# One diffusion-trunk step on one core: kappa's transposes in another PSUM bank, and the product order of two 64-block joins

## The chip, the cores and the metric

The kernel runs on one core of one Trainium2 chip. The metric is the device time of one execution in microseconds (us), as the median of several runs. The core's engines work side by side and meet only at semaphores: TensorE (PE; its weight loads are listed as PEld), VectorE (DVE), ScalarE (ACT), GpSimd (POOL) and SyncE (SP), which issues most of the DMA transfers. TensorE writes only to PSUM, eight banks of 512 fp32 columns on 128 partitions; VectorE and ScalarE read it from there.

## The reference

One layer of a trunk is applied to 128 context tokens and to 256 latent tokens (three tiles of 128), in fp32. A projection feeds two groups of heads, Mamba-2 and RWKV-7, whose outputs go through `w_out`; a mixture of 32 experts follows. The change lies in the RWKV-7 group, which has 16 heads of 64 channels and a forward and a backward direction:

```python
def wkv7_scan(r, w, k, v, kk, a, s0):
    def step(s, inp):
        r_t, w_t, k_t, v_t, kk_t, a_t = inp
        sa = jnp.einsum('bhij,bhj->bhi', s, kk_t)
        s = s * w_t[:, :, None, :] - sa[..., None] * (kk_t * a_t)[:, :, None, :] + v_t[..., None] * k_t[:, :, None, :]
        return s, jnp.einsum('bhij,bhj->bhi', s, r_t)
    ...
mix = jnp.concatenate([ym, yr], axis=-1) @ w_out
```

## The kernel before

The recurrence is not run token by token. For a tile of 128 tokens it is a triangular system: Gram matrices of the scaled keys with each other and with the queries, the inverse of a unit triangular 128 x 128 matrix for each head and direction, and products of that inverse with the values and the incoming state. The work goes in eight **rounds** c = 0 to 7, each for a pair of heads (two heads on 2 x 64 partitions) and both directions d. Within a round there are three units s = 0, 1, 2, each with one token tile for each direction; unit s owns the PSUM banks 2s and 2s+1. Banks 6 and 7 are left over. The code of a round is written out by hand for each engine: `round_pe`, `round_act`, `round_dve`, in the same order for every round, and each engine runs its own list strictly in that order. There is no planner.

A round on TensorE (`round_pe`): the Gram products (`compact_grams`, `gram_pair`); four levels of the inverse on 32 x 32 blocks (`blocks_32`), then blocks of 32 joined to 64 (`pair_products`, `half_inverses`), then **blocks of 64 joined to 128**: for each unit four products of 64 x 64 x 64 (lines 675 to 680) whose result ScalarE copies to `w6` (line 849), and four more (lines 683 to 688) whose result VectorE copies into the inverse (line 1034). Direction 0 uses the array tile at rows 0, columns 64 in the first of the two and direction 1 the tile at rows 64, columns 0; in the second it is the other way round. After that come, written as small functions: `rhs(s)`, `u(s)`, `end_state(s)` and `y_out(s)`. `y_out(2)` is followed by the next round's Gram products; VectorE adds its result to y (lines 1055 and 1056).

Two further kinds of work are laid between these steps:

- **Auxiliary products** (`fill`, `prep_pe`, `tail_pe`), which prepare the next round's operands and finish the round before. They are numbered MEAN to BONUS and take turns in **bank 6**; each waits in `aux_free` until the one before has been read. The last three of a round are BE_T (four 128 x 128 transposes of beta, the scaled key of one kind, line 486), KAP_T (four of kappa, the other kind, the same line) and BONUS (line 490). ScalarE copies BE_T (line 788) and KAP_T (line 790) out of PSUM, each 512 columns wide; VectorE reads BONUS (line 949). In the end of a round the order on TensorE is y_out(1), BE_T, u(2), KAP_T, y_out(2), BONUS; on ScalarE it is the copies of y (line 871), of u(2) (line 858), of BE_T, of KAP_T. VectorE makes beta and kappa (lines 936 and 937).
- **Partial out products** (`partial_out`): up to eight 128 x 512 products with blocks of `w_out` for each round, accumulated in **bank 7** (line 623), read by ScalarE once in the middle of the round (line 836, semaphore `half_rd`).

The semaphores of the change: `aux_act` counts ScalarE's reads of auxiliary products, ten a round; `half_rd` its reads of bank 7; `aux_ps` tells it that an auxiliary product is in PSUM. Every fp32 product leaves two records on PE in the trace, a transpose one.

Of the kernel before, what the change touches and what calls it, by code (L numbers as in the profile page):

```python
# [106 lines left out]
def program(nc, a, out):  # L107
    ctx = ExitStack()
    with ctx:
# [3 lines left out]
        def sem(name):  # L113
            return ctx.enter_context(nc.semaphore(name))

        ps = ctx.enter_context(nc.psum_tensor("ps", [P, 8, 512], F32))
# [145 lines left out]
        half_rd = sem("partial_out_read")  # L262
# [57 lines left out]
        aux_act = sem("aux_read_by_act")  # L320
# [43 lines left out]
        def slot_of(n):  # L364
            return SLOTS[n] if n < R else 1 - (n - R) % 2
# [70 lines left out]
        MEAN, VAR, KSQ, W_UP, A_UP, V_T, G_UP, BE_T, KAP_T, BONUS = 0, 1, 2, 3, 5, 7, 8, 9, 10, 11  # L436

        def aux_bank(c, n, width):
            return ps[:, 6 + n % 2 if c < 0 or (c == 7 and n >= KSQ) else 6, 0:width]

        def aux_free(pe, c, n):

            if n == MEAN:
                pe.wait_ge(aux_dve, c * 2 + 2)
            elif n == VAR:
                pe.wait_ge(aux_dve, c * 2 + 3)
            elif c < 0:
                if n > KSQ:
                    pe.wait_ge(aux_act, c * 10 + (10 + n - 2))
            elif c == 7 and n == KSQ + 1:  # L450
                pe.wait_ge(half_rd, 8)
            else:
                pe.wait_ge(aux_act, c * 10 + (10 + n - 1))
            return aux_bank(c, n, T)
# [9 lines left out]
        def prep_pe(pe, c, n):  # L464

            o = aux_free(pe, c, n)
            if n == KSQ:
                pe.wait_ge(ksq_ok, c + 2)
                pe.matmul(o, bones[:, :], kroot, start=True, stop=True).then_inc(aux_ps, 1)
            elif n < V_T:  # L470
                if n == W_UP:
                    pe.wait_ge(up_loaded, c * 48 + 96)
                i, d = (n - W_UP) // 2, (n - W_UP) % 2
                pe.matmul(o, stw[64 * d:64 * d + 64, i, :], um_a[64 * d:64 * d + 64, 24 + i, :],  # L474
                          start=True, stop=True).then_inc(aux_ps, 1)
            elif n == V_T:
                pe.wait_ge(v_ok, c + 2)
                for j in range(NTILE):
                    mm = pe.transpose(o[:, P * j:P * j + P], v_c[:, P * j:P * j + P], ident[:, :])
                mm.then_inc(aux_ps, 1)  # L480
            elif n == G_UP:
                pe.matmul(o, stw[:, 2, :], um_a[:, 26, :], start=True, stop=True).then_inc(aux_ps, 1)
            elif n < BONUS:
                pe.wait_ge(ab_ok, c * 2 + (n - BE_T + 3))
                for i, (d, j) in enumerate(UNITS):
                    mm = pe.transpose(aux_bank(c, n, 4 * P)[:, P * i:P * i + P], (be, kap)[n - BE_T][:, d, j, :], ident[:, :])
                mm.then_inc(aux_ps, 1)
            else:
                pe.wait_ge(rb_ok, c + 2)
                pe.matmul(o, bones[:, :], rb, start=True, stop=True).then_inc(aux_ps, 1)  # L490

        def tail_pe(pe, c, n, p):

            o = aux_free(pe, c, n)
            src, done = ((y_c, yc_ok), (ysq_c, ysq_ok))[n % 2]
            pe.wait_ge(done, p + 1)
            pe.matmul(o, bones[:, :], src, start=True, stop=True).then_inc(aux_ps, 1)
# [98 lines left out]
        def partial_from(c):  # L596

            return 8 * c if c < 7 else 53

        def partial_at(c, i):  # L600

            places = {6: (0, 2, 3, 5, 6), 7: (0, 1, 3, 4, 6, 7)}.get(c, tuple(range(8)))
            return places.index(i) if i in places else None

        def mamba_block(eng, n):
            i = n % RING
            eng.wait_ge(w_in_slot[i], 16 * (sum(slot_of(n) == i for n in range(N_BLOCKS)) + n // RING + 1))

        def partial_out(pe, c, i):

            k = partial_at(c, i)
            if k is None:
                return
            n, last = partial_from(c) + k, partial_from(c + 1) - partial_from(c) - 1 if c < 7 else 5
            if k == 0 and c:
                pe.wait_ge(half_rd, c)
            mamba_block(pe, n)
            if c < 6:
                src = mixm[:, k, P * (c // 2):P * (c // 2) + P]
            else:  # L620
                pe.wait_ge(pair_ok, k + 2)
                src = um_a[:, k, 0:P]
            pe.matmul(ps[:, 7, :], src, mamba_w[n % RING], start=(k == 0), stop=(k == last)).then_inc(half_ps, 1)  # L623

        def round_pe(pe, c, b, prev, nxt):
# [16 lines left out]
            for l in range(1, 5):  # L642
                for s in range(3):
                    pe.wait_ge(x_ok, c * 15 + (3 * l - 3 + s + 1))
                    blocks_32(pe, s, 0, diag(s), xc[s]).then_inc(yl_ps, 1)
                partial_out(pe, c, 2 * l - 2)
                if l > 1:
                    fill({2: KSQ, 3: W_UP + 1, 4: A_UP + 1}[l])
                if l == 4:
                    gram_pair(pe, c, arr, 4)  # L650
                for s in range(3):
                    pe.wait_ge(yl_ok, c * 12 + (3 * l - 3 + s + 1))
                    if l > 1:
                        pe.wait_ge(xT_ok, c * 12 + (3 * l - 6 + s + 1))
                    blocks_32(pe, s, P, xcT[s], yc[s]).then_inc(zl_ps, 1)
                partial_out(pe, c, 2 * l - 1)
                if l in (2, 3):
                    fill({2: W_UP, 3: A_UP}[l])
                if l < 4:
                    gram_pair(pe, c, arr, l)  # L660
                if l == 1:
                    fill(VAR)
# [9 lines left out]
            fill(G_UP)  # L672
            for s in range(3):
                pe.wait_ge(inv_sb, c * 9 + (3 + s + 1))
                for d in range(2):
                    for h in range(2):
                        a, z = slice(64 * d, 64 * d + 64), slice(64 - 64 * d, 128 - 64 * d)
                        mm = pe.matmul(ps[z, 2 * s, P + 64 * h:P + 64 * h + 64], ax[s][a, h, P:P + 64], x6[s][a, h, :],
                                       start=True, stop=True, tile_position=(64 * d, 64 - 64 * d), skip_group_check=True)
                mm.then_inc(inv_ps, 1)  # L680
            for s in range(3):
                pe.wait_ge(inv_sb, c * 9 + (6 + s + 1))
                for d in range(2):
                    for h in range(2):
                        a, z = slice(64 * d, 64 * d + 64), slice(64 - 64 * d, 128 - 64 * d)
                        mm = pe.matmul(ps[a, 2 * s + 1, P + 64 * h:P + 64 * h + 64], w6[s][z, h, :], xT[s][z, h, d, z],
                                       start=True, stop=True, tile_position=(64 - 64 * d, 64 * d), skip_group_check=True)
                mm.then_inc(inv_ps, 1)
# [83 lines left out]
        def prep_act(act, c, b, n):  # L772

            aux_there(act, c, n)
            src = aux_bank(c, n, T)
            if n == KSQ:
                act.activation(kroot, src, ACT.Ln, bias=tiny[:, 0:1]).then_inc(aux_act, 1)
                return
            elif n < V_T:
                i, d = (n - W_UP) // 2, (n - W_UP) % 2  # L780
                bias = pv1[:, ds(c + (V1[("w0", "a0")[i]] + 8 * d + 1), 1)]
                ins = act.activation((sg, am)[i][:, d, :], src, ACT.Sigmoid, bias=bias)
            elif n == V_T:
                ins = act.activation(vtks[b].rearrange("p j t -> p (j t)"), src, ACT.Copy)
            elif n == G_UP:
                ins = act.activation(g_cs[b], src, ACT.Copy)
            elif n == BE_T:
                ins = act.activation(btks[b].rearrange("p i t -> p (i t)"), aux_bank(c, n, 4 * P), ACT.Copy)
            else:
                ins = act.activation(ktks[b].rearrange("p i t -> p (i t)"), aux_bank(c, n, 4 * P), ACT.Copy)  # L790
            ins.then_inc(aux_act, 1)
# [812 lines left out]
        def _(pe):  # L1604
# [277 lines left out]
            pe.wait_ge(aux_dve, 2)  # L1882
            pe.sem_inc(aux_ps, 2)
            round_pe(pe, 0, 0, False, True)
            for i in range(3):
                round_pe(pe, i * 2 + 1, 1, True, True)
                round_pe(pe, i * 2 + 2, 0, True, True)
# [936 lines left out]
```

## Time and profile before

| | before |
|---|---|
| time, median of 3 runs (lowest, highest) | 1142.96 us (1141.22, 1148.08) |
| span of the profiled execution, which is its own time here | 1147.3 us |
| busy, share of the span: PE / PEld / DVE / ACT / POOL | 94% / 59% / 52% / 30% / 11% |
| KAP_T (with BE_T, line 486): idle time of PE before it | 6.8 us |
| the joins to 128: L678 and L686, busy on PE | 10.9 us and 10.6 us |
| mean granted TensorE clock | 0.976 |

A row of the timeline merges the instructions of one line that follow one another: start, length from the first start to the last end, engine, line, operation, out<-in with the shapes, and their number; in brackets the idle time of the engine before it, and who ended it. The ends of matmuls are modelled, so that the next row can begin before the one above has ended. The granted clock is the share of 2.4 GHz that TensorE was allowed: 1.00, or 0.50 where it was held at 1.2 GHz.

### The profile page before, as it was taken

What the parts mean: (1) busy time and instruction counts of PE and PEld (TensorE: products, weight loads), DVE (VectorE), ACT (ScalarE), POOL (GpSimd) and SP (SyncE); (2) the same over time, 40 slices, a digit from 0 to 9 for tenths busy, and PEclk for the clock granted to TensorE, in tenths of its full rate; (3) what the DMA queues carried; (4) which work ended last, traced back from release to release, by engine and by line L of the source; (5) the groups of instructions that cost most, each with busy time, mean ns of one, the idle gap of its engine ahead of it and who ended that gap; (6) DMA issues with size and microseconds to landing.
All of it is one profiled execution on the core that took longest, in us unless ns stands there. A gap on an engine that the chain in (4) does not pass through costs nothing.

```text
span 1147.3 us, 34095 instructions
## 1 busy us (share of the span) xinstructions
PE 1077.9 (94%) x15276; PEld 681.3 (59%) x15276; DVE 602.1 (52%) x1353; ACT 342.8 (30%) x798; POOL 129.6 (11%) x185
## 2 busy tenths in 40 slices
PE   5999999999998999999999999879999999999995
PEld 4565447666655666675666666565675555545543
DVE  2364015788765657666576656523573343334346
ACT  4222112545432545353544544232330000000002
POOL 7000000121030303030221303000000000000002
PEclk9999999999998999989899998989999999999998
DMA  9955555654201211202021210134398999999884
GB/s 348 355 196 196 208 181 129 182 151 111 74 0 55 66 40 48 59 29 68 20 78 29 65 31 22 31 113 116 148 354 341 415 416 417 416 416 415 359 348 165
DMA packets 82352, 206.80 MB, mean 180 GB/s; under 512 B 12868, under 2 KB 21415, under 8 KB 77607
## 3 DMA queue, kind: packets, MB, share of 16 engines
q1 hardware_dynamic: 75476, 186.81, 44.7%
q10 hardware_dynamic: 5875, 14.80, 3.9%
q0 software_dynamic: 864, 3.15, 0.8%
q8 instruction: 113, 1.85, 0.7%
q14 instruction: 24, 0.20, 0.1%
HBM read 193.15 MB, written 11.58 MB: 178 GB/s over the span
## 4 chain that ended last, share of the span: by engine, by line
PE 91%; DVE 3%; issue 3%; ACT 1%; DMA 1%; ACTq 0%; SPq 0%; DVEq 0%; PEldq 0%
PE ps L1660 17%; PE ps L1240 10%; PE ps L1229 8%; PE ps L560 6%; PE ps L623 6%; PE ps L1260 5%; PE ps L1733 4%; PE ps L1913 3%; PE ps L542 2%; PE ps L1619 2%; PE ps L1814 2%; PE ps L474 2%; PE ps L592 2%; PE ps L699 1%; PE ps L550 1%
## 5 line engine op out<-in xcount | busy, mean ns | idle before, releaser
L1660 PE MATMUL ps<-hT,ring_a 128*128 128x384 f32 x624 | 209.3, 489 | 2.6 <-DVE hT L2353 1.6
L1660 PEld LDWEIGHTS ps<-hT,ring_a 128*128 128x128 f32 x624 | 115.9, 190 | 82.3 <-issue 7.0
L1229 PE MATMUL ps<-scratch,misc 128*128 128x128 f32 x864 | 99.6, 275 | 1.5 <-DVE misc L2777 1.5
L1229 PEld LDWEIGHTS ps<-scratch,misc 128*128 128x128 f32 x864 | 97.9, 192 | 3.1 <-issue 3.1
L1299 ACT ACTIVATE um_a<-ps 128x256 f32<-128x256 f32 x17 | 6.5, 384 | 271.8 <-PE ps L1240 271.8
L560 PEld LDWEIGHTS ps<-ring_a 32*32 32x32 f32 x6144 | 62.6, 106 | 39.9 <-issue 25.9
L2445 DVE SCALAR_TENSOR_TENSOR um_a<-ps,mum,um_a 128x252 f32<-128x252 f32 (+1 forms) x162 | 57.2, 409 | 49.9 <-ACT um_a L2111 48.8
L560 PE MATMUL ps<-ring_a 32*32 32x32 f32 x6144 | 71.3, 195 | 10.2 <-issue 9.9
L1240 PE MATMUL ps<-ring_a,um_a 128*64 128x512 f32 x288 | 63.4, 593 | 1.5 <-DVE um_a L1281 1.5
L1240 PE MATMUL ps<-misc,um_a 128*64 128x512 f32 x128 | 56.3, 592 | 1.4 <-DVE um_a L1281 1.4
L1293 DVE COPY um_a<-ps 128x256 f32<-128x256 f32 x17 | 7.2, 424 | 90.5 <-PE ps L1249 90.5
L623 PE MATMUL ps<-ring_a,mixm 128*128 128x512 f32 x96 | 54.0, 645 | 0.0
L1281 DVE COPY um_a<-ps 128x1024 f32<-128x1024 f32 x17 | 20.8, 1224 | 53.7 <-issue 49.8
L1004 DVE COPY_PREDICATED ring_a<-lvl,ps 128x128 f32<-128x128 int32 x96 | 26.6, 277 | 37.9 <-PE ps L560 37.7
L2111 ACT ACTIVATE um_a<-ps,mum 128x384 f32<-128x384 f32 x27 | 15.7, 581 | 102.5 <-PE ps L1660 102.5
L1240 PEld LDWEIGHTS ps<-ring_a,um_a 128*64 128x64 f32 x288 | 21.0, 137 | 42.0 <-issue 42.0
L1530 POOL TENSOR_SCALAR_AFFINE_SELECT mixm<-mixm 128x512 f32<-128x512 f32 x24 | 18.0, 775 | 231.6 <-DMA mixm<-decay_sum_rows 231.6
L1598 POOL DMA_INDIRECT um_a<-expert_rows,wdt x2 | 2.1, 1052 | 330.5 <-PE ps L1240 330.2
L976 DVE TENSOR_TENSOR ring_a<-ps,tri 128x512 f32<-128x512 f32 x48 | 30.6, 679 | 16.7 <-PE ps L542 16.7
L822 ACT ACTIVATE ring_a<-ps 128x128 f32<-128x128 f32 x96 | 26.4, 277 | 41.3 <-PE ps L560 40.2
L1260 PE MATMUL ps<-ring_a,um_a 128*64 128x512 f32 x144 | 32.9, 598 | 0.7 <-DVE um_a L1293 0.7
L1007 DVE STREAM_TRANSPOSE ring_a<-ring_a 128x128 f32<-128x128 f32 x96 | 29.9, 312 | 3.3
(457 smaller groups left out, 1977.4 us busy)
## 6 DMA issues: line engine op xcount, KB each, us to landing
ring_a<-in_w_ada SPq DMA_DIRECT2D x9, 2048.0 KB, 11.0
ring_a<-in_w_in SPq DMA_DIRECT2D x9, 2048.0 KB, 9.5
ring_a<-in_moe_w_gate SPq DMA_DIRECT2D x18, 1024.0 KB, 9.4
ring_a<-in_moe_w_up SPq DMA_DIRECT2D x18, 1024.0 KB, 11.5
ring_a<-in_moe_w_down SPq DMA_DIRECT2D x18, 1024.0 KB, 11.7
ring_a<-in_w_out SPq DMA_DIRECT2D x59, 256.0 KB, 2.9
misc<-in_moe_w_gate SPq DMA_DIRECT2D x16, 512.0 KB, 9.1
misc<-in_moe_w_up SPq DMA_DIRECT2D x16, 512.0 KB, 11.6
```

Source lines behind the costliest of these rows:

```text
L560: mm = pe.matmul(ps[r, 2 * s + 1, m:m + 32], lhs[r, h, d, :], rhs[r, h, d, :], start=True, stop=True, tile_position=(32 * q, 32 * q), skip ...
L623: pe.matmul(ps[:, 7, :], src, mamba_w[n % RING], start=(k == 0), stop=(k == last)).then_inc(half_ps, 1)
L976: ins = dve.tensor_tensor(gk[p][:, h].rearrange("p d a t -> p (d a t)"), src, tri[:, :, :].rearrange("p i t -> p (i t)"), ALU.mult)
L1004: dve.copy_predicated(xc[s], level_mask(l, False), ps[:, 2 * s + 1, P:2 * P].rearrange("p (h d q) -> p h d q", h=2, d=2)).then_inc(x_ok, 1)
L1007: dve.transpose(xcT[s].rearrange("p a b q -> p (a b q)"), xc[s].rearrange("p a b q -> p (a b q)")).then_inc(xT_ok, 1)
L1229: mm = pe.matmul(ps[:, k // 4, P * (k % 4):P * (k % 4) + P], h2[:, j, P * k:P * k + P], pick[:, j, :], start=(j == 0), stop=(j == NTILE - 1))
L1240: mm = pe.matmul(ps[h, 2 + b, :], xgT[:, b, k, h], gate_up_tile(b, x, k), start=(k == 0), stop=(k == KT - 1), tile_position=(0, CH * x), s ...
L1260: mm = pe.matmul(ps[h, 5 + c, :], hidT[:, b, k, h], wdn[b][x][:, k, BLK * c:BLK * c + BLK], start=(k == 0), stop=(k == 1), tile_position=( ...
L1660: mm = pe.matmul(ps[:, t % 4 if isinstance(t, int) else t, 0:T], slot(n)[:, k, P * c:P * c + P], hT[:, k, :], start=(k == 0), stop=(k == K ...
L1733: mm = pe.matmul(ps[:, i % 4, :], hT[:, k, P * j:P * j + P], slot(n)[:, k, :], start=(k == 0), stop=(k == KT - 1))
L1913: mm = pe.matmul(ps[:, 2 * j + c, :], um_a[:, k, P * j:P * j + P], wout_tile(k)[:, BLK * c:BLK * c + BLK], start=(k == first), stop=(k == ...
L2445: ins = dve.scalar_tensor_tensor(dst, src, mum[:, m, t:t + 1], dst, ALU.mult, ALU.add)
```

## The change

It has two parts.

First, KAP_T of rounds 0 to 6 goes to bank 7, where the partial out products of its round have been read by then. It waits for that read (`half_rd`) and no longer for the read of BE_T. BONUS, which stays in bank 6, now waits for the read of BE_T instead of that of KAP_T. The first partial out product of the next round additionally waits for the read of KAP_T, since it writes bank 7 again. The preparation ahead of round 0 (c = -1), which used both banks already, stays as it is.

Second, in the two joins of 64-blocks the loops over the head h and the direction d are exchanged: before, a unit's four products go direction 0, 0, 1, 1; after, 0, 1, 0, 1, so that the tile of the array changes with every product.

```diff
         def aux_bank(c, n, width):
-            return ps[:, 6 + n % 2 if c < 0 or (c == 7 and n >= KSQ) else 6, 0:width]
+            return ps[:, 6 + n % 2 if c < 0 or (c == 7 and n >= KSQ) else 7 if n == KAP_T else 6, 0:width]
@@ aux_free
             elif c == 7 and n == KSQ + 1:
                 pe.wait_ge(half_rd, 8)
+            elif n == KAP_T:
+                pe.wait_ge(half_rd, c + 1)
+            elif n == BONUS:
+                pe.wait_ge(aux_act, c * 10 + (10 + BE_T))
             else:
                 pe.wait_ge(aux_act, c * 10 + (10 + n - 1))
@@ partial_out
             if k == 0 and c:
                 pe.wait_ge(half_rd, c)
+                pe.wait_ge(aux_act, (c - 1) * 10 + (10 + KAP_T))
@@ round_pe
             for s in range(3):
                 pe.wait_ge(inv_sb, c * 9 + (3 + s + 1))
-                for d in range(2):
-                    for h in range(2):
+                for h in range(2):
+                    for d in range(2):
                         a, z = slice(64 * d, 64 * d + 64), slice(64 - 64 * d, 128 - 64 * d)
                         mm = pe.matmul(ps[z, 2 * s, P + 64 * h:P + 64 * h + 64], ax[s][a, h, P:P + 64], x6[s][a, h, :],
                                        start=True, stop=True, tile_position=(64 * d, 64 - 64 * d), skip_group_check=True)
                 mm.then_inc(inv_ps, 1)
             for s in range(3):
                 pe.wait_ge(inv_sb, c * 9 + (6 + s + 1))
-                for d in range(2):
-                    for h in range(2):
+                for h in range(2):
+                    for d in range(2):
                         a, z = slice(64 * d, 64 * d + 64), slice(64 - 64 * d, 128 - 64 * d)
                         mm = pe.matmul(ps[a, 2 * s + 1, P + 64 * h:P + 64 * h + 64], w6[s][z, h, :], xT[s][z, h, d, z],
```

The instructions keep their order and their number on every engine; what changes is what they wait for. On TensorE, the end of round 0 before, from KAP_T to the bonus (line 743 is the first part of y_out(2); `aux_read_by_act` is the name of `aux_act`, `alpha_beta_ready` tells of beta and kappa, `partial_out_read` is `half_rd`):

```order
L715 MATMUL ps<-ring_a 64x64 [waits rhs_ready]
L715 MATMUL ps<-ring_a 64x64 x7
L486 MATMUL ps<-ident,misc 128x128 [waits alpha_beta_ready,aux_read_by_act]
L486 MATMUL ps<-ident,misc 128x128 x3
L743 MATMUL ps<-ring_a,misc 64x128 [waits u_ready]
```

and the same place after (all lines stand four or five lower):

```order
L720 MATMUL ps<-ring_a 64x64 [waits rhs_ready]
L720 MATMUL ps<-ring_a 64x64 x7
L490 MATMUL ps<-ident,misc 128x128 [waits alpha_beta_ready,partial_out_read]
L490 MATMUL ps<-ident,misc 128x128 x3
L748 MATMUL ps<-ring_a,misc 64x128 [waits u_ready]
```

The transposes behind u(2) have exchanged their wait for ScalarE's read of bank 6 for one on its read of bank 7. On TensorE in round 1, the first partial out product and its neighbours before (line 560 is the blocks of 32, line 623 the partial out product, `block_in_slot_2` its weights):

```order
L560 MATMUL ps<-ring_a 32x32 [waits inverse_level_ready]
L560 MATMUL ps<-ring_a 32x32 x15
L623 MATMUL ps<-ring_a,mixm 128x512 [waits block_in_slot_2,partial_out_read]
L560 MATMUL ps<-ring_a 32x32 [waits level_y_ready]
L560 MATMUL ps<-ring_a 32x32 x15
```

and after:

```order
L564 MATMUL ps<-ring_a 32x32 [waits inverse_level_ready]
L564 MATMUL ps<-ring_a 32x32 x15
L628 MATMUL ps<-ring_a,mixm 128x512 [waits block_in_slot_2,aux_read_by_act,partial_out_read]
L564 MATMUL ps<-ring_a 32x32 [waits level_y_ready]
L564 MATMUL ps<-ring_a 32x32 x15
```

The first of a round's partial out products has one wait more, on ScalarE's read of kappa's transposes.

## Rows read from the trace of the kernel before

**Rows 1.** Page, part 4: the chain that ended last, shares by engine

```profile
PE 91%; DVE 3%; issue 3%; ACT 1%; DMA 1%; ACTq 0%; SPq 0%; DVEq 0%; PEldq 0%
```

**Rows 2.** PE timeline, end of round 0: start us, length us, what [idle <-releaser]

```profile
404.93 0.46 PE L706 MATMUL ps<-pair,misc 64*64 64x64 f32 x16
...
406.35 0.66 PE L486 MATMUL ps<-ident,misc 128*128 128x128 f32 x4
406.93 0.69 PE L715 MATMUL ps<-ring_a 128*64 128x64 f32 x16
408.59 0.66 PE L486 MATMUL ps<-ident,misc 128*128 128x128 f32 x4 [0.97 <-ACT scratch L788]
409.17 0.66 PE L743 MATMUL ps<-ring_a,misc 128*64 128x128 f32 x8
...
410.20 0.65 PE L753 MATMUL ps<-misc,pair 64*64 64x128 f32 x8
410.78 0.91 PE L490 MATMUL ps<-misc,bones 128*128 128x384 f32 x2
411.62 0.41 PE L514 MATMUL ps<-scratch,misc 64*32 64x64 f32 x32
```

**Rows 3.** ACT timeline, the same stretch

```profile
407.66 0.39 ACT L858 ACTIVATE ring_a<-ps 128x256 f32<-128x256 f32 x1 [0.37 <-PE ps L715]
407.94 0.59 ACT L788 ACTIVATE scratch<-ps 128x512 f32<-128x512 f32 x1
409.28 0.60 ACT L790 ACTIVATE scratch<-ps 128x512 f32<-128x512 f32 x1 [0.75 <-PE ps L486]
```

**Rows 4.** DVE timeline, the same stretch

```profile
404.79 0.95 DVE L937 TENSOR_TENSOR misc<-misc 128x768 f32<-128x768 f32 x1
410.90 0.29 DVE L1055 TENSOR_TENSOR hT<-hT,ps 128x128 f32<-128x128 f32 x1 [5.16 <-PE ps L753]
```

**Rows 5.** Line L486 on PE, whole span, who ended its waits: us, times

```profile
  ACT scratch L788: 3.9, 4
  ACT misc L788: 2.9, 3
```

**Rows 6.** Timeline of all engines, round 1, around the two products

```profile
447.34 0.96 PE L678 MATMUL ps<-ring_a 64*64 64x64 f32 x24
...
447.98 0.64 ACT L849 ACTIVATE ring_a<-ps 128x128 f32<-128x128 f32 x3
...
448.31 0.96 PE L686 MATMUL ps<-ring_a 64*64 64x64 f32 x24
...
448.82 0.91 DVE L1034 COPY ring_a<-ps 64x128 f32<-64x128 f32 x3 [0.70 <-PE ps L686]
```

**Rows 7.** Timeline of all engines, round 2, around the two products

```profile
497.92 1.60 PE L678 MATMUL ps<-ring_a 64*64 64x64 f32 x24
...
498.03 0.49 ACT L786 ACTIVATE misc<-ps 128x384 f32<-128x384 f32 x1 [0.62 <-PE ps L482]
...
498.68 0.28 ACT L849 ACTIVATE ring_a<-ps 128x128 f32<-128x128 f32 x1 [0.16 <-PE ps L678]
...
499.31 1.54 PE L686 MATMUL ps<-ring_a 64*64 64x64 f32 x24
...
500.04 0.91 DVE L1034 COPY ring_a<-ps 64x128 f32<-64x128 f32 x3 [2.63 <-PE ps L686]
```

**Rows 8.** Line L678: shortest/median/longest record in ns

```profile
L678 PE MATMUL ps<-ring_a x192: 213/311/366, 395.9 to 761.1; 64*64 64x64 f32 x192
```

**Rows 9.** Line L753: the same columns

```profile
L753 PE MATMUL ps<-misc,pair x64: 269/269/321, 403.3 to 721.7; 64*64 64x128 f32 x64
```

**Rows 10.** Busy time by stretch; PE clock is third from last

```profile
396.00:399.00 3.00, 3.00 (x56) 2.88 (x58) 1.10 (x4) 2.72 (x8) 1.51 (x4) 0.53 0.22 66
447.00:450.00 3.00, 2.80 (x66) 2.19 (x64) 2.24 (x5) 2.96 (x9) 2.67 (x5) 1.00 0.24 68
498.00:501.00 3.00, 3.00 (x52) 2.88 (x54) 0.90 (x4) 2.49 (x7) 1.05 (x4) 0.50 0.24 66
```

## The prediction

> **What bounds the kernel now.** I read the chain of waits first: 91% of the span is TensorE's own work [rows 1], so a change counts for what it takes off TensorE's line, and for little on any other engine. Then I read the timeline where the change acts, the end of a round. In round 0, TensorE makes the transposes of beta (L486, 406.35), the products u(2) (L715, 406.93), and then stands still for 0.97 us before the transposes of kappa (L486, 408.59); behind them are queued the products of y_out(2) (L743 to L753) and the bonus (L490) [rows 2]. ScalarE shows why: it must first copy u(2) (L858), then beta's bank (L788, done at 407.94 + 0.59 = 408.53), and only then is bank 6 free [rows 3]. The totals say that this is no single case: L486 was held by L788 seven times, 3.9 + 2.9 = 6.8 us, 0.97 us each [rows 5], once in each round that prepares a next one. VectorE meanwhile waits 5.16 us for y_out(2) [rows 4], and the next round's first products (L514) start right behind the bonus [rows 2]. So TensorE alone sets the end of a round, and that wait is on the line.
>
> **Part one: kappa's transposes go to bank 7.** Removed is the wait for L788. In its place stand three waits, each long met: on the copy of the partial out products (made in the middle of the round), on beta's copy for the bonus (408.53 against 410.78), and, for the first partial out product of the next round, on kappa's copy (L790, done at 409.88 today [rows 3], before the next round begins at 411.62 [rows 2]). No instruction is added, on no engine.
> The new place of the transposes: u(2) has 16 records, two for each of its 8 products; it is 0.69 us long, of which about 0.22 us is the last record running out, so its last start is at 406.93 + 0.47 = 407.40. From the last start of one group to the first of the next went 0.20 us here (beta's transposes last start at 406.35 + 0.66 - 0.27 = 406.74, u(2) begins at 406.93). So kappa's begin at 407.60, if kappa is there: VectorE has it at 404.79 + 0.95 = 405.74 [rows 4], 1.86 us earlier. Their cost, 0.58 us from start to the next group's start (408.59 to 409.17), stays, and ends at 408.18. y_out(2) needs the copy of u(2) besides, done at 407.66 + 0.39 = 408.05, and 0.06 us for the signal (408.53 to 408.59): 408.11. The later of the two is 408.18, against 409.17. Gain 0.99 us a round, **7 x 0.99 = 6.9 us**. What was idle time becomes the transposes' cover: ScalarE copies u(2) and beta while TensorE transposes kappa. The next to be late would be y_out(2) itself, which then waits for nothing. Behind it all of y_out(2), the bonus, VectorE's additions (L1055, which ended their wait on L753) and the next round's L514 move by the same 0.99 us; ScalarE copies kappa at 408.53 instead of 409.28 and is free by 409.13.
>
> **Part two: the order of the products at L678 and L686.** Four products per unit, 24 a round on two diagonal tiles of the array; before, two in a row use one tile (A A B B), now they alternate (A B A B). Count and size stay. How fast the new order runs, no row of before shows for just these tiles, so I take neighbours. At full clock L678 takes 0.96 us for 12 products [rows 6]; less a last record of 0.21 [rows 8], over 11 steps: 0.068 us a product of 64 columns. Alternating order on two diagonal tiles is what L753 does: (0.65 - 0.27) / 3 = 0.127 us for 128 columns [rows 2, 9], 0.063 for 64. So A A B B already runs within 0.005 us of an alternating pair. Four tiles in turn (L706) do better: (0.46 - 0.21) / 7 = 0.036 us [rows 2], which bounds the gain from above. Transposes, one record of 128 columns after another on the whole array, bound it from below: (0.66 - 0.27) / 3 = 0.13 us a record [rows 2], so 0.13 us for a product's two records of 64 columns if nothing overlapped.
> I take the nearest row, L753, and with it a gain of 24 x 0.005 = 0.1 us a round at most; on the path still less, since ScalarE's copies of the three units (L849, 0.64 us together [rows 6]) lie between the two groups. **I count 0.**
> L753 alternates row groups within one bank and still takes 0.127 us for its two records, where one after the other would take 0.26 us. The Trainium skill (TensorEngine Tiling (Array Packing), Gotcha 1: PSUM Pressure) says that "Different row tiles cannot access same PSUM bank simultaneously". By that rule the alternation would buy serial products, and the sum would be the slow rival's below; the trace speaks against it.
>
> **The sum.** The profiled execution is 1147.3 us long, 4.3 us over the median of 1142.96 and near the slowest run (1148.08). Against it: 1147.3 - 6.9 - 0 = 1140.4. Against the median: 1142.96 - 6.9 = **1136.0 us**, 0.6% less.
>
> **The rivals.**
> *A, the alternation pays too.* For it: L706 shows that the array takes 64 x 64 products at 0.036 us. Against: L753, two tiles in turn, has no such pace. Worth: in round 2, at half clock (1.2 of 2.4 GHz) [rows 10], VectorE's copies (L1034) begin at 500.04, and TensorE is still at L678 until L686 begins at 499.31 [rows 7]. With half the time at L678, the first L849 is bound by G_UP's copy (L786, done at 498.52) instead of 498.68, and L686 begins at 498.52 + 0.28 + 0.06 = 498.86, 0.45 us earlier; a product takes (1.54 - 0.31) / 11 = 0.11 us there [rows 7, 8], and its own first four at half of that give 4 x 0.05 = 0.2 more: 0.65 us. At full clock the copies L849 already follow without such a wait, and only the last, 4 x 0.032 = 0.13 us, is left. Of the eight rounds five were at half clock there, as in the first and last of the three rows shown, and three at full, as in the second [rows 10]: 5 x 0.65 + 3 x 0.13 = 3.6 us. Time 1136.0 - 3.6 = 1132.4 us.
> Of this rival the Trainium skill (TensorE: Matmul & The Clock Gate, Part 3, The mechanism) has the rule: a weight load overlaps running products only where its row group is another. By that rule A A B B would load half of its weights in the open, and rival A would hold; that A A B B is no slower than L753 speaks against it.
> *B, the clock takes part of it back.* At these products the granted clock is 0.50 to 0.53 in five rounds and 1.00 in three [rows 10]; which rounds fall low may change as all rounds shift. L678's start to L1034's takes 448.82 - 447.34 = 1.48 us at full and 500.04 - 497.92 = 2.12 at half clock [rows 6, 7]; 3.0 us at half clock hold at most 1.5 us of work at full. Were all three good rounds to go low: at most 4.5 us, time 1140.5 us. The same may go the other way: five rounds at full clock are 5 x 0.64 = 3.2 us less.
> *C, slower than before: the alternating tiles run one after the other.* They write one bank. The price: 0.13 instead of 0.068 us a product, 24 x 0.062 = 1.5 us a round at full clock and 3.0 at half, 3 x 1.5 + 5 x 3.0 = 19.5 us, less 6.9: 1155.6 us. From 6.9 / (8 x 24) = 0.036 us more a product it eats the whole gain. L753 speaks against it, as above.
> *D, the wait moves to VectorE*: kappa's transposes would wait for L937 and now hold up y_out(2). It is 1.86 us early, and would have to be that late before a microsecond is lost.
>
> **How the numbers follow.** Forecast 0.68, A 0.18, B 0.10, C with D 0.04. The three runs lie from 1.7 us under to 5.1 us over their median, so each case has some 2 to 3 us of its own. The range: from A's 1132.4 less 1.9, 1130.5, to B's 1140.5 with 1 us on top, 1141.5; outside are C and the tails of A and the forecast, under 2 in 10. A measurement of this kernel can tell about 1% from no change, so the bounds are 1131.5 and 1154.4 us. Faster by over 1%: 0.4 of A's 0.18 and about 0.1 of the forecast's 0.68, 0.14. Slower by over 1%: 0.03, C. Within 1%: 0.83.
>
> **What would show it.** Part one: at the end of seven rounds kappa's transposes follow u(2) within about 0.2 us, without a wait for ScalarE's copy of beta; y_out(2) starts 1.0 us earlier after u(2) began (1.25 us instead of 2.24), and the next round's L514 follows the bonus as before. If TensorE's idle time appears ahead of y_out(2) or at L514 instead, part one is wrong. Part two: the 24 records of L678 and L686 at full clock keep about 0.96 us; 0.6 us would be rival A, 1.6 or more rival C. Where the span falls by more than the seven waits and these records are unchanged, the granted clock in the eight stretches has moved.

## The result and the profile after

| | before | changed |
|---|---|---|
| time, median of 20 runs each (lowest, highest) | 1145.09 us (1140.33, 1151.82) | 1137.78 us (1132.62, 1144.25) |
| ratio changed / before, 95% interval | | 0.9927 (0.9910 to 0.9944) |
| span of the profiled execution (its time) | 1147.3 us | 1142.5 us (1144.25 us) |
| idle time of PE before KAP_T, rounds 0 to 6 | 6.8 us | 0 |
| mean granted TensorE clock, of the profile / of the runs | 0.976 / 0.978 (the runs of before beside the experiments) | 0.973 / 0.979 |

The kernel is 0.73% faster by the ratio, 8.4 us of 1145.09, with an interval from 6.4 to 10.3 us; the two medians are 7.3 us apart. The forecast was 1136.0 us, 0.6% less, in a range of 1130.5 to 1141.5. It started from the median of three runs, 1142.96 us; over 20 runs the kernel before has 1145.09, from which the same 6.9 us give 1138.2.

The chain of waits in the page after is TensorE's own work as much as in [rows 1]:

```profile
PE 91%; DVE 4%; issue 3%; ACT 1%; DMA 1%; DVEq 0%; ACTq 0%; SPq 0%; PEldq 0%
```

The end of round 0 on TensorE, the place of [rows 2] (every line of the code now stands four or five lower: L490 are the transposes, L720 is u(2), L748 to L758 y_out(2), L494 the bonus, L518 the next round):

```profile
411.43 0.66 PE L490 MATMUL ps<-ident,misc 128*128 128x128 f32 x4
412.02 0.69 PE L720 MATMUL ps<-ring_a 128*64 128x64 f32 x16
412.63 0.66 PE L490 MATMUL ps<-ident,misc 128*128 128x128 f32 x4
413.22 0.66 PE L748 MATMUL ps<-ring_a,misc 128*64 128x128 f32 x8
...
414.25 0.65 PE L758 MATMUL ps<-misc,pair 64*64 64x128 f32 x8
414.83 0.91 PE L494 MATMUL ps<-misc,bones 128*128 128x384 f32 x2
415.67 0.41 PE L518 MATMUL ps<-scratch,misc 64*32 64x64 f32 x32
```

ScalarE beside it, the place of [rows 3], and VectorE's additions, that of [rows 4]:

```profile
412.75 0.38 ACT L863 ACTIVATE ring_a<-ps 128x256 f32<-128x256 f32 x1 [0.38 <-PE ps L720]
413.03 0.59 ACT L793 ACTIVATE scratch<-ps 128x512 f32<-128x512 f32 x1
413.51 0.60 ACT L795 ACTIVATE scratch<-ps 128x512 f32<-128x512 f32 x1
```

```profile
414.95 0.29 DVE L1060 TENSOR_TENSOR hT<-hT,ps 128x128 f32<-128x128 f32 x1 [4.12 <-PE ps L758]
```

No row on TensorE has an idle time in brackets any more. Kappa's transposes begin 0.61 us after u(2) instead of 1.66, before ScalarE begins its copies of u(2) and beta; y_out(2) follows 1.20 us after u(2) began instead of 2.24; the next round begins 4.24 us after beta's transposes instead of 5.27. ScalarE makes its two copies of 512 columns back to back. VectorE's wait, 5.16 us before, is 4.12. All seven rounds look so: 1.20 or 1.21 us from beta's transposes to kappa's, against 2.24 or 2.25.

The two products of the second part, in a round at full clock (round 2) and in one at half clock (round 3), the places of [rows 6] and [rows 7]:

```profile
500.00 0.91 PE L683 MATMUL ps<-ring_a 64*64 64x64 f32 x24
...
500.96 0.91 PE L691 MATMUL ps<-ring_a 64*64 64x64 f32 x24
...
501.46 1.84 DVE L1039 COPY ring_a<-ps 64x128 f32<-64x128 f32 x6 [1.31 <-PE ps L691]
```

```profile
551.38 1.55 PE L683 MATMUL ps<-ring_a 64*64 64x64 f32 x24
...
552.72 1.49 PE L691 MATMUL ps<-ring_a 64*64 64x64 f32 x24
...
553.41 1.21 DVE L1039 COPY ring_a<-ps 64x128 f32<-64x128 f32 x4 [3.42 <-PE ps L691]
```

0.91 us instead of 0.96 at full clock, 1.55 and 1.49 instead of 1.60 and 1.54 at half. From the first product to VectorE's copies it is 1.46 us instead of 1.48, and 2.03 instead of 2.12. The new order saves the tail of one record, not a part of the pace: the 24 records at full clock start over 0.74 us before and over 0.70 after, and in the middle of the group eight records fit into 0.40 us in either order. The first row is the kernel before (window 447.82:447.83), the second the changed one (500.35:500.36); a row holds the records that run in its window:

```profile
447.61 0.40 PE L678 MATMUL ps<-ring_a 64*64 64x64 f32 x8
500.17 0.40 PE L683 MATMUL ps<-ring_a 64*64 64x64 f32 x8
```

In both, the starts come in pairs by then, 0.004 to 0.007 us apart, and a pair follows the one before it after 0.058 us.

### The profile page after: what moved, and what is told of

It is laid out like the page before. It is cut to its first block, busy times and chain, and to the rows that moved or that the text cites. A ratio compares the mean times of both kernels' runs of the same rounds, so it can differ in the third digit from the quotient of the medians.

```text
span 1142.5 us, 34097 instructions
## 1 busy us (share of the span) xinstructions
PE 1080.6 (95%) x15276; PEld 683.4 (60%) x15276; DVE 601.5 (53%) x1353; ACT 341.9 (30%) x798; POOL 129.4 (11%) x185
## 4 chain that ended last, share of the span: by engine, by line
PE 91%; DVE 4%; issue 3%; ACT 1%; DMA 1%; DVEq 0%; ACTq 0%; SPq 0%; PEldq 0%
PE ps L1665 17%; PE ps L1245 10%; PE ps L1234 8%; PE ps L564 6%; PE ps L628 6%; PE ps L1265 5%; PE ps L1738 4%; PE ps L1918 3%; PE ps L546 2%; PE ps L1624 2%; PE ps L1819 2%; PE ps L478 2%; PE ps L596 2%; PE ps L463 1%; PE ps L704 1%
```

## The experiments

Ratios are against runs of the kernel before, made beside each experiment on the same chip. The theory: the wait for ScalarE's copy of beta was on the line that sets the time, it was the whole effect, and the order of the products matters little. The rivals are those of the prediction.

**Part one alone.** The order of the products is put back in both joins:

```diff
-                for h in range(2):
-                    for d in range(2):
+                for d in range(2):
+                    for h in range(2):
```

> Part one alone: kappa's transposes in bank 7 with the new waits, the products at L678 and L686 in the old order. My theory (the wait for ScalarE's copy of beta was the whole effect): the seven waits of 0.97 us go, 6.9 us off the time of before, ratio 0.994, and the records of the two joins keep 0.74 us from first to last start at full clock. The rival (the new order carries a good part): only about half of the whole change, ratio 0.996 to 0.997.

Ratio 0.9926 (0.9899 to 0.9953), as much as the whole change. In its profile line L490 has no waits:

```profile
L490 PE MATMUL ps<-ident,misc x64: 272/273/329, 349.3 to 708.2; 128*128 128x128 f32 x64
its engine sat idle before it (us, times) until:
who waited for it (us, times):
```

**Part two alone.** The loops are exchanged as in the changed kernel, but kappa's transposes stay in bank 6 with the old waits.

> Part two alone: directions alternate in the two joins, kappa's transposes stay in bank 6 behind ScalarE's copy of beta. My theory: the products already ran at the pace of alternating tiles, 0.058 us each at full clock; only the last record of a group comes 0.05 us sooner, 6 groups a round, mostly hidden behind ScalarE's copies: 0 to 1 us, ratio 0.999 to 1.000, and the seven waits of 0.97 us stand as before. Rival A (alternating tiles halve the pace): 3.6 us, ratio 0.997, and 12 products take 0.4 us instead of 0.74.

Ratio 1.0006 (0.9979 to 1.0033): no difference that can be measured. The waits are the old ones, and the joins are those of the changed kernel; the first two rows are the waits before L486 (us in total, times), the last two the products in round 2 at full clock:

```profile
  ACT scratch L788: 3.9, 4
  ACT misc L788: 2.9, 3
```

```profile
500.03 0.92 PE L678 MATMUL ps<-ring_a 64*64 64x64 f32 x24
500.99 0.92 PE L686 MATMUL ps<-ring_a 64*64 64x64 f32 x24
```

Rival A's 0.997 lies just outside the interval; what excludes it more clearly is the second fence, 0.92 us where the prediction gave 0.6 for it.

**The bank without the gain of the wait.** The changed kernel, in which kappa's transposes in bank 7 wait for beta's copy again:

```diff
             elif n == KAP_T:
                 pe.wait_ge(half_rd, c + 1)
+                pe.wait_ge(aux_act, c * 10 + (10 + BE_T))
```

> The changed kernel with the one wait put back: kappa's transposes go to bank 7 and still wait for ScalarE's copy of beta. My theory (the wait is the cost, the bank is only what allows it to go): the 0.97 us of idle time before kappa's transposes come back in all seven rounds and the time returns to that of before, ratio 0.999 to 1.000. The rival (writing a bank that nobody reads at that moment is itself the gain): ratio stays near 0.993 to 0.995.

Ratio 1.0004 (0.9979 to 1.0028): the gain is gone. TensorE's timeline at the end of round 0 and the total of the waits before the transposes (L491 here; the profile calls the one who ended them "issue"):

```profile
411.29 0.63 PE L491 MATMUL ps<-ident,misc 128*128 128x128 f32 x4 [1.02 <-issue]
```

```profile
  issue: 7.1, 7
```

So it is the wait that costs, and the bank is only what lets it go.

**ScalarE's copy made longer, before and after.** In rounds 0 to 6 ScalarE copies beta's bank twice, the first time into a tile that nobody reads; once in the kernel before, once in the changed one:

```diff
             elif n == BE_T:
+                if c >= 0:
+                    act.activation(extra[:, :], aux_bank(c, n, 4 * P), ACT.Copy)
                 ins = act.activation(btks[b].rearrange("p i t -> p (i t)"), aux_bank(c, n, 4 * P), ACT.Copy)
```

> The kernel before, in which ScalarE copies beta's bank twice in each of rounds 0 to 6, the first time into a tile that nobody reads; one more copy of 512 columns, 0.59 us long, 0.48 us behind the next one. My theory (ScalarE's copy stands on the line of the round's end): the wait before kappa's transposes grows from 0.97 to about 1.45 us in each of the seven rounds, 3.4 us more in all, ratio 1.003. The rival (the end of a round has slack behind that wait): ratio 1.000.

Ratio 1.0039 (1.0008 to 1.0070). The waits before L487, the transposes there, are 10.2 us in total instead of 6.8:

```profile
  ACT scratch L791: 5.8, 4
  ACT misc L791: 4.4, 3
```

3.4 us more, 0.49 a round, as expected, and the time follows (4.5 us, of an interval of 0.9 to 8.0).

> The changed kernel with the same second copy of beta's bank. My theory: the copies now lie beside kappa's transposes and y_out(2); the bonus needs beta's copy only 1.2 us later than it is done, and ScalarE's next work on the line waits for the next round's products. So nothing is lost: no wait before kappa's transposes, y_out(2) at the same 1.20 us after u(2), ratio against before as the changed kernel's, 0.993. The rival (ScalarE is still on the line): 3.4 us more than the changed kernel, ratio 0.996.

Ratio 0.9923 (0.9897 to 0.9950), that of the changed kernel. Its timeline at the end of round 0, rows of TensorE and ScalarE:

```profile
410.93 0.69 PE L721 MATMUL ps<-ring_a 128*64 128x64 f32 x16
...
411.55 0.66 PE L491 MATMUL ps<-ident,misc 128*128 128x128 f32 x4
411.66 0.38 ACT L866 ACTIVATE ring_a<-ps 128x256 f32<-128x256 f32 x1 [0.38 <-PE ps L721]
411.94 0.59 ACT L795 ACTIVATE extra<-ps 128x512 f32<-128x512 f32 x1
...
412.13 0.66 PE L749 MATMUL ps<-ring_a,misc 128*64 128x128 f32 x8
412.42 0.61 ACT L796 ACTIVATE scratch<-ps 128x512 f32<-128x512 f32 x1
```

y_out(2) (L749) still begins 1.20 us after u(2) (L721), before beta's second copy has even begun. The same copy of ScalarE cost 0.49 us a round on the line before, and no cost of it can be seen now (3.4 us more, a ratio of 0.996, lies outside the interval). Together the two kernels show both halves of the step: what the wait was made of, and that it has cover now.

**Six products in a row on one tile.** This asks why the order did not matter. In both joins direction 0 of all three units goes first, then direction 1 (the first join shown; the units' signals come with direction 1):

```diff
-            for s in range(3):
-                pe.wait_ge(inv_sb, c * 9 + (3 + s + 1))
-                for h in range(2):
-                    for d in range(2):
+            for d in range(2):
+                for s in range(3):
+                    if d == 0:
+                        pe.wait_ge(inv_sb, c * 9 + (3 + s + 1))
+                    for h in range(2):
```

> The changed kernel with the opposite order in both joins: direction 0 of all three units first, six products in a row on one tile of the array, then direction 1, six in a row on the other; the semaphores of the units come only at the end. If the pace of 0.058 us a product at full clock is not set by how the two tiles alternate, the 24 records keep 0.70 to 0.75 us from first to last start where they need not wait for ScalarE. If the two tiles run at once and the queue merely looked past two products before, six in a row on one tile cost 0.107 us or more a product, and the 24 records take 1.2 us or more at full clock. The time is worse in either case, since the first unit's result comes with the last one's: 0.3 to 0.6 us later in each join, 5 to 10 us in all, ratio against before 0.997 to 1.002.

Ratio 1.0106 (1.0064 to 1.0149). The joins in a round at full clock (round 4) and in one at half (round 3):

```profile
612.71 1.43 PE L684 MATMUL ps<-ring_a 64*64 64x64 f32 x24
...
614.04 1.43 PE L694 MATMUL ps<-ring_a 64*64 64x64 f32 x24
```

```profile
560.66 2.45 PE L684 MATMUL ps<-ring_a 64*64 64x64 f32 x24
562.91 2.40 PE L694 MATMUL ps<-ring_a 64*64 64x64 f32 x24
```

Counted as in the prediction, six in a row take (1.43 - 0.22) / 11 = 0.110 us a product; two in a row, before, 0.068, by [rows 6, 8]; alternating, now, (0.91 - 0.21) / 11 = 0.064. This count spreads the slow first step and the tail over all products. The records themselves say it more sharply. Where one tile works alone (window 613.75:613.76), four of them take the time of the eight above:

```profile
613.57 0.39 PE L684 MATMUL ps<-ring_a 64*64 64x64 f32 x4
```

A tile alone starts a record every 0.058 us, 0.117 us a product of two records; with both tiles at work two records start in that time. So the two tiles do work at the same time, in the old order already: two products in a row on one tile are not enough to lose that, six are. The array's gain from alternating was there before the change. How far TensorE looks ahead between two and six wasn't tried, but this trace hints at it: at the hand-over the starts are in pairs again for some 0.2 us, from 0.52 us after the first one, when by count nine of the first tile's twelve records have started. The second tile seems to begin while three records, one and a half products, are still ahead of it; the trace doesn't name the tile of a record, so this is argued.

The kernel is 12 us slower than before, where 3 us faster to 2 us slower was expected, and its clock is lower too, 0.963 in the mean of its runs against 0.978. By the straight line of the next paragraph 14 us of time go with that difference of clock; at equal clock this kernel would lie 6 to 7 us above the changed one, within the 5 to 10 us expected for the order. Why the clock is lower wasn't taken apart.

**The granted clock.** The runs of the kernel before spread over 12 to 17 us on one chip, and the clock goes with them: over 57 of them, beside the experiments so far and the kernels with six and fourteen products below, the correlation of time and mean granted clock is -0.87. A straight line, with one slope for all kernels of these series and for the 20 runs of the result, and a level of its own for each kernel, gives 0.95 us less for each 0.001 more of clock. To see whether TensorE's waits ahead of the joins bear on it, the changed kernel was given full-size products that nobody reads, in bank 6 ahead of the transposes of v in rounds 0 to 6, where TensorE often waits for VectorE's block joins: six, fourteen or three.

```diff
             elif n == V_T:
+                if c >= 0:
+                    keep_warm(pe, o[:, 0:P], 6)
                 pe.wait_ge(v_ok, c + 2)
```

> The changed kernel with six products of 128 columns more, of the identity with itself, into bank 6 ahead of the transposes of v in rounds 0 to 6, where TensorE often waits for the block joins on VectorE. 0.65 us of work a round at full clock, 4.6 us if none of it is hidden. The question is the granted clock, which fell to half in five of eight rounds of before and in five of the changed kernel near the joins. If the fall follows the waits of TensorE in that stretch, fewer rounds fall, each worth 0.6 to 1.5 us, and the time is about that of the changed kernel or up to 4 us less, ratio 0.989 to 0.994. If the fall has nothing to do with them, the products cost 2 to 5 us, ratio 0.995 to 0.998.

> As the kernel with six such products, with fourteen: 1.5 us a round at full clock, 10.7 us if none is hidden. If the fall of the clock follows the waits, no round falls near the joins any more; eight rounds at full clock are worth at most 5 x 1.5 = 7.5 us, so the time is between the changed kernel's less 3 us and plus 5 us, ratio 0.990 to 0.998. If not, all of the products are paid for: ratio 1.000 to 1.003.

> The changed kernel with three products of the identity ahead of the transposes of v, 0.33 us of work a round at full clock, 2.3 us in all, half of what the kernel with six had. If the clock in the joins can be held with less work, the time is below that of six products: ratio against before 0.986 to 0.989. If three are too few, the rounds fall as in the changed kernel and the work is paid on top: ratio 0.993 to 0.996, mean granted clock near 0.979 as there.

> The kernel with six such products again, since its first six runs left a wide interval (ratio 0.9887, 0.984 to 0.9933). If it is faster than the changed kernel (0.9927), the ratio is 0.987 to 0.991 with the mean granted clock near 0.988; if the first result was a chance, the ratio is 0.992 to 0.995.

Six gave 0.9887 (0.9840 to 0.9933) and, again, 0.9903 (0.9869 to 0.9936), with mean clocks of 0.988 and 0.986; fourteen gave 1.0007 (0.9978 to 1.0035) at 0.988; three gave 0.9905 (0.9872 to 0.9938) at 0.985. My price for the products was half of the true one: each leaves two records, and six take about 1.4 us (1.33 from the first record's start to the last's), fourteen 3.2 us. So fourteen lose what the clock gives, and three give about as much as six. Since the intervals of six and of three overlap that of the changed kernel, the changed kernel was run once more beside the one with three:

> The changed kernel itself, on the chip and in the call of the kernel with three filling products, so that the two share the runs of before. Expected as in its first runs: ratio 0.993, mean granted clock 0.979.

> The kernel with three filling products again, beside the changed kernel. If the fill is worth something, its ratio is 0.002 to 0.004 below that of the changed kernel in this call, with a mean granted clock of 0.984 to 0.987 against 0.979; if not, the two ratios agree within 0.001.

The changed kernel again: 0.9941 (0.9910 to 0.9972), mean clock 0.977, median of 12 runs 1140.2 us. With three products: 0.9892 (0.9857 to 0.9927), mean clock 0.986, median of 6 runs 1132.8 us. The means of the two are 6.5 us apart, with a standard error of 1.8. By the straight line the 0.008 of clock between them are worth 8 us, so the clock can account for all of it. Busy time by stretch, 3 us at the joins of the first three rounds and of the last (the busy us of PE, PEld, DVE, ACT and POOL; the clock is third from last); first the changed kernel, then that with three products:

```profile
400.00:403.00 3.00, 2.90 (x69) 2.64 (x68) 1.20 (x5) 2.57 (x7) 0.56 (x3) 0.80 0.23 66
450.50:453.50 3.00, 2.82 (x61) 2.68 (x62) 0.95 (x4) 2.49 (x7) 1.42 (x4) 0.68 0.19 49
499.00:502.00 3.00, 2.73 (x72) 2.23 (x75) 2.13 (x6) 2.93 (x8) 2.39 (x5) 1.00 0.22 66
...
751.50:754.50 3.00, 3.00 (x50) 2.71 (x52) 0.81 (x3) 1.62 (x6) 0.00 (x0) 0.50 0.05 18
```

```profile
397.00:400.00 3.00, 2.73 (x69) 2.19 (x72) 1.46 (x6) 2.96 (x9) 1.76 (x5) 1.00 0.23 66
447.00:450.00 3.00, 2.76 (x81) 2.39 (x80) 1.50 (x6) 2.74 (x8) 1.41 (x4) 1.00 0.19 51
495.00:498.00 3.00, 2.73 (x84) 2.32 (x82) 2.42 (x7) 2.55 (x8) 2.31 (x5) 1.00 0.24 71
...
740.00:743.00 3.00, 3.00 (x56) 2.75 (x52) 0.57 (x2) 1.64 (x6) 0.00 (x0) 0.50 0.06 19
```

In the profile of the changed kernel five of the eight rounds are below 1.00 at the joins; with three products only the last is, the round that has no transposes of v and so no filling. The kernel with three products is faster than the changed one by 0.5% where the two ran side by side; against the changed kernel's first runs it is 0.2%, which is not clear of the noise. That the filling moves the clock is shown by these pairs of runs; why a round falls and another doesn't, with nearly the same rows ahead of it, is not.

## Why the prediction was right

*What bounds the kernel.* Confirmed: a wait taken off TensorE's line came off the time, and a second copy on ScalarE cost 0.49 us a round where it stood on that line and nothing that could be seen where it did not.

*Part one, 0.99 us a round.* The next round now begins 5.27 - 4.24 = 1.03 us earlier after beta's transposes; 7 x 1.03 = 7.2 us against the 6.9 of the sum. The sum was 0.04 us a round too careful, for one term, the time from u(2)'s start to kappa's transposes: 0.61 us, where I had put 0.47 + 0.20 = 0.67. The other terms held: the transposes themselves take 0.59 us (0.58 forecast), beta's copy is done 1.2 us before the bonus needs it, and the new wait on kappa's copy is met before the next round begins. That y_out(2) would be bound by TensorE and not by the copy of u(2) came out as worked out, though by little: the copy is done at 413.13, 0.09 us before y_out(2) begins, and the prediction allowed 0.06 for the signal. What the first experiment leaves, 8.5 us for part one alone against 7.2 in the timeline, lies within its interval of 5.4 to 11.6 us; at equal clock the straight line above puts part one alone 5.7 us under before, and the changed kernel 7.4.

*Part two, 0.* Confirmed, by the runs of part two alone and by the rows: 0.02 us a round at full clock and 0.09 at half, some 0.5 us over eight rounds, which no run here can tell from nothing. The reading that decided it was the right one, and for the reason given: L753, which alternates already, showed the pace of an alternating pair, and L678 was at that pace. The 0.004 us that remain between the two orders, 0.068 and 0.064, are no pace: they are the delay of the last record, 0.048 us, divided by 11. The six in a row add what the reading of before did not show, the pace of one tile alone: 0.117 us a product, and 0.110 with the hand-over in it.

*The rivals.* A (the alternation pays too, 3.6 us) fell: 0.91 us for the 24 records, not 0.6. C (the tiles run one after the other since they write one bank) fell: 0.064 us a product. The Trainium skill's sentence that different row tiles cannot access one PSUM bank at the same time (TensorEngine Tiling (Array Packing), Gotcha 1: PSUM Pressure) doesn't agree with the trace here: alternating row groups that write one bank, each its own 64 partitions of it, keep 0.064 us a product, against 0.110 for six in a row on one tile. The Trainium skill's rule that a weight load overlaps running products only where its row group is another (TensorE: Matmul & The Clock Gate, Part 3, The mechanism) is not borne out by the trace either. Two in a row cost no more than alternating ones once the pairs run. Six in a row, all of one row group, start a record of 64 columns every 0.058 us. Records of 384 columns, six times as long, follow one another after (2.10 - 0.49) / 5 = 0.322 us at full clock in the changed kernel (window 46:47.5; 0.49 us is the length of one), which is 0.054 us for 64 columns:

```profile
45.60 2.10 PE L1665 MATMUL ps<-hT,ring_a 128*128 128x384 f32 x6
```

So hardly any of the weights are loaded in the open in the six in a row; what they lose is the work of the second tile. D did not occur, line L490 waits for nobody. B, the clock, neither gave nor took anything that stands out: 0.979 in the mean of the changed kernel's runs and 0.977 in its second series, 0.978 in the runs of before. The profile after happens to be the longest of its 20 runs (1144.25 us, clock 0.973), so the two profiled spans are only 4.8 us apart, and the sum against before's own span (1140.4) missed that of after (1142.5) by 2.1 us; by the straight line, the difference of their clocks, 0.976 and 0.973, is worth 2.9 us. (Wherever both are listed, a run's time is 1.7 to 1.9 us more than its span; so the time of before's profiled run, which its table puts at the span, was probably some 1149 us.)

## What to carry to other kernels

When a narrow result has to wait for a buffer, look for a bank whose owner is done with it at that moment; here the wait that went was worth its whole length, since the engine behind it is the bound, and a longer copy on ScalarE cost nothing that could be seen once it was off that line. Before an order is rearranged so that parts of the array overlap, compare the present pace of a product with a neighbour that already has the wanted order: if they agree, the overlap is there. Where the clock falls in some rounds, count that separately, since it moves a single run by more than such a change does.

## What was not expected of the hardware

Three full-size products a round, some 0.8 us of work that nobody needs, made the kernel faster. In the profile, TensorE's granted clock stayed at 1.00 (2.4 GHz) at the joins of seven rounds, where without them it had fallen in five of eight to 0.50 (1.2 GHz) for all or a part of the stretch. In the kernel before, the fall in round 3 came in a stretch with two waits of TensorE, 0.67 and 1.01 us; the clock was 1.00 from 545 to 549 us and 0.50 from 550 to 553:

```profile
546.90 0.38 PE L586 MATMUL ps<-merge,ring_a 32*32 32x64 f32 x10 [0.67 <-issue]
...
550.66 0.53 PE L592 MATMUL ps<-ring_a,merge 32*64 32x32 f32 x10 [1.01 <-issue]
```

That these waits brought the fall is not shown. And on two diagonal tiles of 64 x 64, two products in a row on one tile keep both tiles at work (0.068 us a product over the whole group, alternating 0.064), while six in a row do not (0.110).
